# Expert products in another order, the carried decay and the split of the sums on GpSimd

### What is the reference?

```python
D_MODEL = 1024; SEQ = 4096; SSD_HEADS = 16; SSD_HEAD_DIM = 64
SSD_GROUPS = 2; SSD_STATE = 128; SSD_CHUNK = 128
N_EXPERTS = 32; TOP_K_IN_GROUP = 2; D_EXPERT = 256
...
    # ssd_chunked, one direction, per chunk of 128 positions
    a_cs = jnp.cumsum(jnp.moveaxis(da, 2, -1), axis=-1)
    decay_in = jnp.exp(jnp.where(lower, a_cs[..., :, None] - a_cs[..., None, :], -jnp.inf))
    scores = jnp.einsum('bclgn,bcsgn->bcgls', cc, bc)
    y_diag = jnp.einsum('bcgls,bcgrls,bcsgrp->bclgrp', scores, decay_in, xr)
    states = jnp.einsum('bclgn,bcgrl,bclgrp->bcgrpn', bc, decay_to_end, xr)
    def step(carry, inp):
        st, dec = inp
        return carry * dec[..., None, None] + st, carry
    ...
    y_off = jnp.einsum('bclgn,bcgrpn,bcgrl->bclgrp', cc, prev, jnp.exp(a_cs))
...
    # hier_moe, top 2 of 32 experts for each token
    for e in range(N_EXPERTS):
        a = jax.nn.silu(t @ w1[e]) * (t @ w3[e])
        out = out + comb[:, e:e + 1] * (a @ w2[e])
```

### Which lines change?

There are two copies of the scores' tile instead of one. The multiply of the carried state by its decay and the split of the sums are done by GpSimd with the same operations; the multiply stands at the head of GpSimd's work for a chunk, ahead of its wait for the chunk before, and the split in the first chunk of a group, behind the issue of a DMA and the square roots. In the expert stage TensorE takes H(n) in one piece, then T(n+2), Y(n-1), A(n), and VectorE copies A(n) at the end of its step instead of A(n-1) at the start. ScalarE's list in the expert stage is as it was: `exT(n+2)`, then `exS(n)`.

```diff
--- before.py
+++ after.py
@@ -155,6 +155,8 @@
     v_vn, v_gt, v_yT, v_ss, v_fc, v_x1, v_h2, v_rt = sig("v_vn"), sig("v_gt"), sig("v_yT"), sig("v_ss"), sig("v_fc"), sig("v_x1"), sig("v_h2"), sig("v_rt")
     v_ex, v_cmb = sig("v_ex"), sig("v_cmb")
 
+    g_cd = sig("g_cd")
+    g_dt = sig("g_dt")
     g_pro, g_rx, g_ef, g_ln, g_ra = sig("g_pro"), sig("g_rx"), sig("g_ef"), sig("g_ln"), sig("g_ra")
 
     d_c0, d_c1, d_c2, d_sel, d_winx = dsig("d_c0"), dsig("d_c1"), dsig("d_c2"), dsig("d_sel"), dsig("d_winx")
@@ -259,7 +261,7 @@
     RR1 = sb("RR1", [128, 2, 2048], BF16)
     Ef1 = sb("Ef1", [128, 16, 128], BF16)
     Eb = sb("Eb", [128, 16, 128], BF16)
-    scT = sb("scT", [128, 2, 128], BF16)
+    scT = [sb(f"scT{i}", [128, 2, 128], BF16) for i in range(2)]
     carry = sb("carry", [128, 16, 64], F32)
     cbk = sbs("cbk", 2, [128, D], BF16)
     xw = sb("xw", [128, 16, 64], BF16)
@@ -441,7 +443,7 @@
         e.matmul(bank(b)[:, 128:256], lhsT=ones_f, rhs=da, start=True, stop=True).then_inc(*p_dt.up(u, "cum"))
 
     def pe_dtT(e, u):
-        e.wait_ge(*v_dt[u, "sp"])
+        e.wait_ge(*g_dt[u, "sp"])
         b, held = R1.take(("trc", u), v_dt[u, "csT"])
         for w in held:
             e.wait_ge(*w)
@@ -449,7 +451,7 @@
         for c4 in range(CPT):
             ins = e.transpose(out=pb[0:96, c4 * 128:(c4 + 1) * 128], in_=sp3[:, c4].rearrange("p d a h -> p (d a h)"), identity=ident_bf)
         ins.then_inc(*p_dt.up(u, "trc"))
-        e.wait_ge(*v_dt[u, "gp"])
+        e.wait_ge(*g_dt[u, "gp"])
         b, held = R1.take(("trg", u), v_dt[u, "gT"])
         for w in held:
             e.wait_ge(*w)
@@ -697,10 +699,10 @@
 
     def act_scT(e, b):
         k = where["sc", b]
-        if b > 0:
-            e.wait_ge(*v_ef[b - 1, "m", 1])
+        if b > 1:
+            e.wait_ge(*v_ef[b - 2, "m", 1])
         e.wait_ge(*p_chk[b, "sc"])
-        e.activation(out=scT[:].rearrange("p g l -> p (g l)"), in_=bank(k)[:, 0:256], func=AF.Copy).then_inc(*a_sct.up(b))
+        e.activation(out=scT[b % 2][:].rearrange("p g l -> p (g l)"), in_=bank(k)[:, 0:256], func=AF.Copy).then_inc(*a_sct.up(b))
 
     def act_decay(e, b, q, d):
         k = where["dec", b, q, d]
@@ -884,28 +886,6 @@
             e.wait_ge(*g_ef[u - 2])
         e.tensor_tensor(out=w_, in0=bank(k)[:, 128:256], in1=cs, op=ALU.subtract).then_inc(*v_dt.up(u, "w"))
 
-    def dve_dtsplit(e, u):
-        dw = dws[u % 2]
-        dt_, cs, g_, r_, w_ = [dw[:, i, :] for i in (0, 4, 5, 6, 8)]
-        e.wait_ge(*a_dt[u, "g"])
-        e.tensor_tensor(out=g_, in0=g_, in1=cs, op=ALU.subtract).then_inc(*v_dt.up(u, "g"))
-        if u > 0:
-            e.wait_ge(*p_dt[u - 1, "trg"])
-        for src, tile, name in ((cs, sp3, "sp"), (g_, gp3, "gp")):
-            tv = [tile[:, :, :, i, :] for i in range(3)]
-            s4 = src.rearrange("p (c d h) -> p c d h", d=2, h=16)
-            r4 = r_.rearrange("p (c d h) -> p c d h", d=2, h=16)
-            e.wait_ge(*v_dt.last())
-            e.tensor_copy(out=tv[0], in_=s4).then_inc(*v_dt.up(u, name, 0))
-            e.wait_ge(*v_dt.last())
-            e.tensor_tensor(out=r4, in0=s4, in1=tv[0], op=ALU.subtract).then_inc(*v_dt.up(u, name, 1))
-            e.wait_ge(*v_dt.last())
-            e.tensor_copy(out=tv[1], in_=r4).then_inc(*v_dt.up(u, name, 2))
-            e.wait_ge(*v_dt.last())
-            e.tensor_tensor(out=tv[2], in0=r4, in1=tv[1], op=ALU.subtract).then_inc(*v_dt.up(u, name))
-        e.wait_ge(*a_dt[u, "we"])
-        e.tensor_tensor(out=w_, in0=w_, in1=dt_, op=ALU.mult).then_inc(*v_dt.up(u, "wd"))
-
     def dve_dtT(e, u):
         k = where["trc", u]
         if u > 0:
@@ -947,7 +927,7 @@
         if b > 0:
             e.wait_ge(*p_st[b - 1])
         e.wait_ge(*v_xs[b, "x"])
-        e.wait_ge(*v_dt[b // 4, "wd"])
+        e.wait_ge(*g_dt[b // 4, "wd"])
         e.tensor_tensor(out=xw[:], in0=xs[b % 3][:], in1=bcl(dwb(b, 8), [128, 16, 64]), op=ALU.mult).then_inc(*v_xw.up(b))
 
     def dve_ef_add(e, b, g):
@@ -960,16 +940,7 @@
         if g == 0:
             e.wait_ge(*a_sct[b])
         e.wait_ge(*v_ef[b, "a", g])
-        e.tensor_tensor(out=ef[:, hs, :], in0=ef[:, hs, :], in1=bcm(scT[:, g, :], [128, 8, 128]), op=ALU.mult).then_inc(*v_ef.up(b, "m", g))
-
-    def dve_cdec(e, b):
-
-        if b == 0 or b == NCH - 1:
-            return
-        e.wait_ge(*a_cbk[b])
-        e.wait_ge(*v_car.last())
-        e.wait_ge(*a_dt[b // 4, "dc"])
-        e.tensor_tensor(out=carry[:], in0=carry[:], in1=bcl(dwb(b, 9), [128, 16, 64]), op=ALU.mult).then_inc(*v_car.up(b, "d"))
+        e.tensor_tensor(out=ef[:, hs, :], in0=ef[:, hs, :], in1=bcm(scT[b % 2][:, g, :], [128, 8, 128]), op=ALU.mult).then_inc(*v_ef.up(b, "m", g))
 
     def dve_car(e, b):
         if b == NCH - 1:
@@ -980,7 +951,7 @@
             e.wait_ge(*d_tok0[0])
             e.tensor_copy(out=crf, in_=bank(k, 2)).then_inc(*v_car.up(b))
         else:
-            e.wait_ge(*v_car.last())
+            e.wait_ge(*g_cd[b])
             e.tensor_tensor(out=crf, in0=crf, in1=bank(k, 2), op=ALU.add).then_inc(*v_car.up(b))
 
     def dve_yo(e, b):
@@ -1067,7 +1038,6 @@
             dve_hT(e, 1, kp)
         dve_dtda(e, 0)
         dve_dtcs(e, 0)
-        dve_dtsplit(e, 0)
         dve_dtT(e, 0)
         for c4 in range(4):
             dve_xn(e, 2, c4)
@@ -1093,7 +1063,6 @@
             for s in range(4):
                 b = 4 * u + s
                 nxt = b + 1 < NCH
-                dve_cdec(e, b)
                 if s < 3:
                     dve_B(e, b + 1)
                     dve_xs(e, b + 1)
@@ -1112,8 +1081,6 @@
                     dve_ef_add(e, b + 1, 0)
                     if s < 3:
                         dve_ef_mul(e, b + 1, 0)
-                if s == 0 and u + 1 < NT:
-                    dve_dtsplit(e, u + 1)
                 for job in jobs_of(u, s):
                     dve_job(e, job)
                 if u + 3 < NT:
@@ -1144,11 +1111,44 @@
             e.wait_ge(*v_xn[u - 1, c4])
         pool_root(e, stt[:, 8 + c4:9 + c4], stt[:, c4:c4 + 1], D * EPS, 1, u, c4)
 
+    def pool_cdec(e, b):
+
+        if b == 0 or b == NCH - 1:
+            return
+        e.wait_ge(*a_cbk[b])
+        e.wait_ge(*v_car[b - 1])
+        e.wait_ge(*a_dt[b // 4, "dc"])
+        e.tensor_tensor(out=carry[:], in0=carry[:], in1=bcl(dwb(b, 9), [128, 16, 64]), op=ALU.mult).then_inc(*g_cd.up(b))
+
+    def pool_dtsplit(e, u):
+
+        dw = dws[u % 2]
+        dt_, cs, g_, r_, w_ = [dw[:, i, :] for i in (0, 4, 5, 6, 8)]
+        e.wait_ge(*v_dt[u, "w"])
+        e.wait_ge(*a_dt[u, "g"])
+        e.tensor_tensor(out=g_, in0=g_, in1=cs, op=ALU.subtract).then_inc(*g_dt.up(u, "g"))
+        if u > 0:
+            e.wait_ge(*p_dt[u - 1, "trg"])
+        for src, tile, name in ((cs, sp3, "sp"), (g_, gp3, "gp")):
+            tv = [tile[:, :, :, i, :] for i in range(3)]
+            s4 = src.rearrange("p (c d h) -> p c d h", d=2, h=16)
+            r4 = r_.rearrange("p (c d h) -> p c d h", d=2, h=16)
+            e.wait_ge(*g_dt.last())
+            e.tensor_copy(out=tv[0], in_=s4).then_inc(*g_dt.up(u, name, 0))
+            e.wait_ge(*g_dt.last())
+            e.tensor_tensor(out=r4, in0=s4, in1=tv[0], op=ALU.subtract).then_inc(*g_dt.up(u, name, 1))
+            e.wait_ge(*g_dt.last())
+            e.tensor_copy(out=tv[1], in_=r4).then_inc(*g_dt.up(u, name, 2))
+            e.wait_ge(*g_dt.last())
+            e.tensor_tensor(out=tv[2], in0=r4, in1=tv[1], op=ALU.subtract).then_inc(*g_dt.up(u, name))
+        e.wait_ge(*a_dt[u, "we"])
+        e.tensor_tensor(out=w_, in0=w_, in1=dt_, op=ALU.mult).then_inc(*g_dt.up(u, "wd"))
+
     def pool_keep(e, u):
 
         dw = dws[u % 2]
         c0 = S // 128 - 4 - 4 * u
-        e.wait_ge(*v_dt[u, "wd"])
+        e.wait_ge(*g_dt[u, "wd"])
         for dst, i in ((E_F, 7), (W_F, 8), (dec_F, 9)):
             ins = e.tensor_copy(out=dst[:, c0:c0 + CPT, :], in_=dw[:, i, :].rearrange("p (c h) -> p c h", h=32)[:, :, 0:16])
         ins.then_inc(*g_ef.up(u))
@@ -1183,11 +1183,13 @@
             for c4 in range(4):
                 pool_rx(e, u, c4)
             if u == 1:
+                pool_dtsplit(e, 0)
                 pool_keep(e, 0)
         npc = 0
         for u in range(NT):
             for s in range(4):
                 b = 4 * u + s
+                pool_cdec(e, b)
                 e.wait_ge(*a_cv[u, 7]) if s == 0 else e.wait_ge(*v_y[b - 1])
                 if b < 8:
                     e.dma_start(out=wz_d[b * 128:(b + 1) * 128, :], in_=w_in[b * 128:(b + 1) * 128, 0:3072]).then_inc(*d_wzc.up(b))
@@ -1197,6 +1199,8 @@
                         npc += 1
                 if u + 3 < NT:
                     pool_rx(e, u + 3, s)
+                if s == 0 and u + 1 < NT:
+                    pool_dtsplit(e, u + 1)
                 if s == 1 and u + 1 < NT:
                     pool_keep(e, u + 1)
                 if b == NCH - 7:
@@ -2130,19 +2134,15 @@
```

(36 more changed lines are left out.)

### Where does the old version spend its time?

The page is one execution under the profiler, slowest core; times in us unless marked ns, Lnnn a source line. Parts: engine busy times, 40 slices in busy tenths (PEclk is TensorE's granted clock), DMA queues, the critical chain, the costliest instruction groups (busy, mean ns, idle before and its releaser), DMA issues.

```text
span 2200.7 us, 35024 instructions; the slowest of 8 cores (2161.0 to 2200.7 us)
## 1 busy us (share of the span) xinstructions
PE 1643.8 (75%) x10115; PEld 818.9 (37%) x10115; DVE 1370.4 (62%) x2017; ACT 1013.4 (46%) x1610; POOL 662.4 (30%) x949
## 2 busy tenths in 40 slices
PE   0889988889866589888989898988827798897000
PEld 0544444444433234443434343444414344443000
DVE  3247677877863466767666766767534544454777
ACT  4355565555644445555554555555423233332222
POOL 2001001111010112133333233332244444553886
PEclk9977899999997889999999999999859899998555
DMA  9648789977867875587877798963138678877687
GB/s 254 160 99 194 184 209 216 201 168 209 186 123 187 196 198 134 130 139 124 156 124 137 129 137 128 146 142 104 36 93 268 225 263 284 295 268 254 206 274 260
DMA packets 186409, 398.27 MB, mean 181 GB/s; under 512 B 75989, under 2 KB 88025, under 8 KB 180850
## 3 DMA queue, kind: packets, MB, share of 16 engines
q1 hardware_dynamic: 140082, 247.90, 38.0%
q0 software_dynamic: 45856, 147.36, 34.9%
q10 hardware_dynamic: 288, 0.79, 0.1%
HBM read 450.95 MB, written 165.85 MB: 280 GB/s over the span
## 4 chain that ended last, share of the span: by engine, by line
PE 48%; DMA 15%; issue 12%; DVE 11%; POOL 7%; ACT 5%; SPq 1%; DVEq 1%; ACTq 0%; POOLq 0%
PE PS L1421 8%; PE PS L418 7%; DMA wt<-wc_s,IDXW 7%; PE PS L2143 5%; PE PS L473 5%; PE PS L1504 3%; POOL yg L2327 3%; PE PS L1491 3%; PE PS L2164 2%; DMA cs_s<-csT 2%; PE PS L1500 2%; DMA winx<-w_in 2%; PE PS L522 2%; PE PS L523 2%; PE PS L2130 1%
## 5 line engine op out<-in xcount | busy, mean ns | idle before, releaser
L1421 PE MATMUL PS<-wz,hTc 128*128 128x512 bf16 x1536 | 366.8, 382 | 0.2 <-DVE xr L1713 0.2
L2143 PE MATMUL PS<-wt,hsT 128*128 128x512 bf16 x760 | 208.3, 399 | 48.6 <-DMA wt<-wc_s,IDXW 48.4
L2192 ACT ACTIVATE hsT<-PS 128x1024 bf16<-128x1024 bf16 x95 | 97.4, 1025 | 259.2 <-PE PS L2130 248.4
L1421 PEld LDWEIGHTS PS<-wz,hTc 128*128 128x128 bf16 x1536 | 148.5, 99 | 169.8 <-issue 5.7
L418 PE MATMUL PS<-hT,winx 128*128 128x512 bf16 x768 | 195.3, 406 | 15.7 <-ACT Ef L713 11.4
L1921 POOL TENSOR_SCALAR sm<-sm 128x1 f32<-128x1 f32 (+1 forms) x96 | 22.4, 233 | 437.8 <-ACT junk L1604 194.2
L2273 POOL DMA_INDIRECT wt<-wc_s,IDXW x95 | 94.7, 997 | 162.4 <-PE PS L2164 147.5
L1591 ACT ACTIVATE junk<-xr 128x1024 bf16<-128x1024 f32 x32 | 33.9, 1058 | 219.3 <-DVE xr L1713 219.3
L522 PE MATMUL PS<-RR,gT 128*128 128x512 bf16 x256 | 105.7, 413 | 32.5 <-ACT scT L703 19.9
L473 PE MATMUL PS<-pre,dgall 128*128 128x512 bf16 x480 | 117.1, 397 | 11.7 <-DVE pre L847 6.2
L418 PEld LDWEIGHTS PS<-hT,winx 128*128 128x128 bf16 x768 | 75.7, 103 | 119.1 <-issue 65.2
(11 more groups left out here) (295 smaller groups left out, 3726.5 us busy)
## 6 DMA issues: line engine op xcount, KB each, us to landing
wc_s<-w13p POOLq DMA_DIRECT2D x64, 512.0 KB
ys_s<-yst SPq DMA_DIRECT2D x95, 256.0 KB
xin<-x SPq DMA_DIRECT2D x32, 512.0 KB, 6.9
xin<-w_ada SPq DMA_DIRECT2D x32, 512.0 KB, 6.4
wc_s<-w2p POOLq DMA_DIRECT2D x32, 512.0 KB
xr<-x SPq DMA_DIRECT2D x32, 512.0 KB, 6.7
x_s<-xr SPq DMA_DIRECT2D x32, 512.0 KB, 9.8
xc<-x_s SPq DMA_DIRECT2D x32, 512.0 KB, 7.5
```

The source lines that it names most:

```text
L1421: e.matmul(bank(k + n), lhsT=hTc[p % 3][:, kc, :], rhs=wz[:, kc, c0:c0 + 512], start=(kc == 0), stop=False)
L2143: ins = e.matmul(bank(k), lhsT=hsT[i % 3][:, kc, :], rhs=wt[i % NSTR][:, kc * 512:(kc + 1) * 512], start=(kc == 0), stop=(kc == 7))
L2192: e.activation(out=flat(hsT[i % 3]), in_=bank(k).bitcast(BF16), func=AF.Copy).then_inc(*a_ex.up(i, "T"))
```

### What were the times without the change?

| | us |
|---|---|
| median of 3 runs (2212.28 to 2313.79) | 2229.38 |
| the profiled execution | 2202.28 |
| its span on the slowest core | 2200.7 |
| TensorE busy, share of the span | 1643.8 (75%) |
| VectorE busy | 1370.4 (62%) |
| ScalarE busy | 1013.4 (46%) |
| GpSimd busy | 662.4 (30%) |

### Faster or slower?

New time over old: 1.0325, so slower.

The changed kernel took 2295.35 us (median of 10 runs, 2269.22 to 2422.34); the kernel before, run beside it, took 2213.45 us (10 runs). The ratio is 1.0325, 95% interval 1.0268 to 1.0382: slower. In some executions of every kernel here, before and after, some cores run at a lower granted TensorE clock and the time is some per cent longer; ratios and verdicts are of executions without this. The profiled execution has a span of 2273.5 us on its slowest core, 72.8 us over that of before.

What follows compares the result with a forecast made beforehand. The expert loop's chain through TensorE, ScalarE and VectorE was taken to set each tile's step: +70 us there, less 15 us in the backward stage, gave +55 us, so 2285 us, range 2225 to 2335.

Steps and rivals of the forecast that it cites:

- the mechanism: Expert loop: ScalarE's copy for tile n+2, ahead of the SiLU of tile n, can only start after the up products.
- The step of a tile: Expert loop: 2.5 us from up products to A(n), then 2.0 us of TensorE work, 4.5 to 4.6 us a tile.
- The late weights: Expert loop: average tile 3.93 us, 3.15 undisturbed, rest late weights (38.8 us in the stretch); the longer step hides most.
- the sum of the stage: Expert loop: 95 tiles at 4.55 us, 432 us against 373, so +59; with late weights not all hidden, +70 us.
- The backward stage: Backward stage: VectorE rid of 30 multiplies and seven splits, ScalarE's scores copy freed; only 15 us taken back.
- the second place for the scores frees that copy: Backward stage: the second scores buffer frees ScalarE's copy, behind which TensorE waited 19.9 of its 27.7 us.
- The two ways out: Whole kernel: two cases, about 2225 us if the backward stage gives more back, over 2330 us if TensorE's clock falls.
- the backward stage gives back 40 us: Strongest way to no loss: backward stage returns 40 us or more, expert loop loses only 40; time about 2225 us.
- TensorE's granted clock falls in the new gaps: TensorE's granted clock falls in the gaps the new order makes; the time is then over 2330 us.

### Why the prediction came out right, and where its terms were off

The prediction was +55 us (2285 us, slower by over 2% at 0.62). The time was 2295.35 us, inside the range, 82 us over the median before and by the ratio 1.0325 about 72 us. The direction and the mechanism held; that the time came within 10 us of the forecast is in part luck, as the loss was 17 us larger by the ratio and the forecast had started from a median of three runs, 2229.38 us, that ten runs put at 2213.45.

**The main cause.** TensorE got a new order in the expert loop and ScalarE did not. In the new order all eight up products (by w1 and w3) of tile n stand ahead of the transposes of the rows of tile n+2, and the transposes of A(n), the gated result, end the same step. ScalarE's list still has the copy of those rows (1.02 us) ahead of the SiLU of tile n, and the gated product, which A(n) needs, is behind the SiLU. So the SiLU waits for transposes it has no use for. TensorE stands still 1.29 us a tile, and the expert stage takes 467.1 us against 384.1. Two runs show it from both sides: the order alone, put into the kernel before, made the stage 467.7 us and the kernel 64 us slower; and in the changed kernel, the SiLU moved ahead of the copy, and nothing else, brought the stage to 388.2 us and the kernel to 2225.91 us, against 2225.17 before. The Trainium skill says in "PSUM — Partial Sum Buffer", section "Engine vs sequencer instructions", that the queues of ScalarE, VectorE and GpSimd are strictly first in, first out; the trace agrees, as the SiLU sat 1.60 us behind a copy with its input complete.

**The step of a tile, forecast 4.55 us, measured 4.74 at the median and 4.84 in the mean.** The forecast followed one tile from the end of its up products through ScalarE's copy and SiLU, the gated product and the transposes of A to the end of the next up products. The chain was right link by link, but its terms measured 4.88 us in sum for the tile of the timeline, where the forecast had 4.52:

| term | forecast | measured |
|---|---|---|
| from the end of the up products to the copy (transposes and gap, less the overlap) | 0.54 | 0.68 |
| start of the copy to start of the gated product | 1.46 | 1.40 |
| gated product | 0.42 | 0.43 |
| gap to the transposes of A | 0.10 | 0.14 |
| transposes of A and the eight up products, start to end | 2.0 | 2.23 |

The last one is the term that was most off: the up products start 0.34 us behind the start of the two short transposes, where before they started 0.11 us behind them (1852.22 and 1852.11 us). In the records the load of their weights begins at 1854.61 us, behind the transposes' own of 1854.27, and the products at 1854.64; why it doesn't begin sooner is not shown. The same 0.23 us stayed when the SiLU was moved ahead: 3.38 us a tile against 3.15.

**The late weights, a step that missed in size.** The prediction took all that the average step had over the undisturbed one for weights that arrive late (3.93 less 3.15 us, some 65 us in 84 tiles), although the row that it read has 38.8 us of them. Another 8.2 us there are waits for the copy of A, and 668 up products took 398 ns in the mean against 379 at the median, which is an estimated 13 us. It then left 11 us of late weights in the changed kernel. Measured there: 3.3 us or less on seven cores and 11.1 us on one.

So the sum of the stage, forecast +70 us, came to +83 with errors both ways. The mean step was 0.29 us longer than forecast, 27 us over the stage. Against that stand the 11 us of late weights and 4 us because the mean step before was 3.97, not 3.93 us. The rest, 1 to 2 us, is at the two ends of the stage.

**The backward stage, forecast -15 us; the step that failed.** The prediction read that TensorE waited 19.9 us behind the scores' copy and took it that the second place for the scores frees that copy. The row was a single wait, and the copy stood behind a transfer that had nothing to do with its buffer. The chain of the kernel before (core 1; start us, us, what):

```profile
646.56 22.75 DMA cs_s<-csT
...
669.78 0.39 ACT scT L703
```

The chain of the changed kernel (core 4) shows the same place, with the second buffer in it:

```profile
632.91 0.68 SPq L1262
633.68 0.47 SPq L1264
634.24 27.27 DMA cs_s<-csT
661.58 0.24 ACTq L734
661.98 0.39 ACT scT L705
662.50 0.59 PE PS L524
```

The store of the split sums takes 27 us to land; ScalarE, which issues their reload (ACTq), waits for it, and only then comes the copy. TensorE's wait there is still 18.4 us on this core.

What the second place did free is a wait that the prediction did not count: TensorE's transposes of the split sums stood 21.8 us, in seven places, waiting for the scores' copy. The time moved elsewhere. In the changed kernel these transposes wait for GpSimd's split instead, 11.8 us here and 4.3 us at the other sum (TensorE's groups, 150 to 760 us, before on core 1 and after on core 4):

```profile
L458 PE MATMUL PS<-cbf_t,gp 128*48 128x128 bf16 x56 | 5.5, 257 | 21.8 <-ACT scT L703 21.8
```

```profile
L460 PE MATMUL PS<-cbf_t,gp 128*48 128x128 bf16 x56 | 4.9, 237 | 11.8 <-POOL gp L1143 11.8
```

With the second place alone, put into the kernel before, the transposes' wait fell to 1.1 us, a wait of 22 to 34 us appeared ahead of the decay products on six of eight cores, and the kernel measured 1.0006 (0.9946 to 1.0066).

The cores differ, and the kernel's time is that of the slowest. From the profiled executions, per core (TensorE's wait behind the scores' copy, the longest landing of the store, and the start of the last chunk product, us):

| core | 0 | 1 | 2 | 3 | 4 | 5 | 6 | 7 |
|---|---|---|---|---|---|---|---|---|
| wait, before | 12.7 | 19.9 | 20.3 | 13.3 | 20.8 | 12.7 | 19.3 | 13.0 |
| wait, after | 0 | 20.8 | 20.7 | 0 | 18.4 | 0 | 0 | 15.1 |
| store, before | 18.7 | 22.8 | 24.0 | 19.7 | 23.3 | 19.2 | 23.8 | 19.4 |
| store, after | 7.1 | 27.7 | 27.3 | 14.2 | 27.3 | 11.1 | 9.7 | 22.6 |
| last product, before | 738.0 | 752.6 | 737.2 | 723.7 | 744.8 | 731.7 | 742.0 | 729.0 |
| last product, after | 709.3 | 744.4 | 742.7 | 709.9 | 747.3 | 710.6 | 711.8 | 737.9 |

On four cores the store lands soon enough, the wait is gone, and the stage ends 14 to 30 us earlier. On the other four it ends between 8 us earlier and 9 us later, and these four have the longest spans (2259.6 to 2273.5 us against 2246.4 to 2255.2), so little or nothing of the gain reaches the kernel's time (last chunk product of the slowest core: 752.6 us on core 1 before, 747.3 on core 4 after). It is not the second place that removes the wait: with that alone the wait stood on all eight cores (12.4 to 22.6 us), as with TensorE's new expert order alone. In two other kernels with the whole new backward part it was gone on three and on four cores. Why the store lands at such different times is open. The times show no gain either: the changed kernel was 3.25% slower, the kernel with the new expert order alone 2.9%.

VectorE also became less light than its list. It lost 30 multiplies of 1.22 us and seven splits (10 operations each, 18 us in all), 55 us, but its busy time from 150 to 750 us fell only from 420.5 to 401.4 us (core 4). Single groups have grown (core 4 after, 150 to 760 us):

```profile
L943 DVE TENSOR_TENSOR Ef<-Ef,scT 128x1024 bf16<-128x1024 bf16 x64 | 53.5, 847 | 7.3 <-ACT scT L705 1.9 <-DVE Ef L936 0.5
L936 DVE TENSOR_TENSOR Ef<-Ef,Eb 128x1024 bf16<-128x1024 bf16 x62 | 48.1, 776 | 6.2 <-ACT Eb L715 6.0
...
L821 DVE TENSOR_SCALAR xnb<-xin,stt 128x1024 bf16<-128x1024 f32 x20 | 30.4, 1520 | 13.6 <-POOL stt L1106 13.6
```

These operations had means of 691, 690 and 767 ns before, which is 9.9, 5.3 and 15.1 us less: 30 of the 55 us went there. Whether this also kept the stage from becoming shorter is not shown; TensorE was busy 483 of these 600 us before and 485 after.

**The two ways out.** The prediction named two: the backward stage gives back 40 us, and TensorE's granted clock falls in the new gaps. Neither occurred; the clock rose. The windows of core 1, first the kernel before, then the changed one (window, us, busy us of PE, PEld, DVE, ACT and POOL, granted clock, DMA share, GB/s):

```profile
1660.00:1960.00 300.00, 254.25 (x1638) 134.26 (x1637) 149.01 (x232) 101.14 (x148) 146.52 (x147) 0.93 0.79 269
```

```profile
1660.00:1960.00 300.00, 214.81 (x1351) 103.45 (x1349) 116.19 (x195) 80.49 (x124) 122.91 (x123) 0.99 0.66 217
```

### What carries over to other kernels?

A loop that runs over several engines has one order in each engine's list, and these must be skewed alike: whoever moves an operation of one engine checks, for each operation that hands it work, what stands ahead of it in its own list. Write down the chain of one step over all engines with the gaps, and compare it with the work of the busiest engine before moving anything. And read how many times a wait occurred, and what its releaser was itself waiting for, before taking the row as a gain.

### What did the hardware show that was not expected?

- VectorE and GpSimd stop each other. On core 4 of the changed kernel (timeline; start us, us) a VectorE operation (L821) with a median of 0.75 us before took 2.32 us beside a GpSimd multiply, and a bf16 product of 0.69 us took 2.20:

```profile
263.25 0.72 DVE L936 TENSOR_TENSOR Ef<-Ef,Eb 128x1024 bf16<-128x1024 bf16 x1
...
263.39 2.34 POOL L1121 TENSOR_TENSOR carry<-carry,dw 128x1024 f32<-128x1024 f32 x1
...
264.07 2.20 DVE L943 TENSOR_TENSOR Ef<-Ef,scT 128x1024 bf16<-128x1024 bf16 x1
...
279.41 1.89 POOL L1121 TENSOR_TENSOR carry<-carry,dw 128x1024 f32<-128x1024 f32 x1
...
279.54 2.32 DVE L821 TENSOR_SCALAR xnb<-xin,stt 128x1024 bf16<-128x1024 f32 x1 [0.91 <-POOL stt L1106]
```

  They end 0.54 and 0.56 us after the GpSimd operation does (at 265.73 and 281.30; ends on GpSimd are rough, but its next instruction starts at 265.68 and 281.25). That is little less than what each takes alone, as if VectorE had done next to nothing meanwhile. The other way round, the first GpSimd multiply began inside a VectorE product (263.25 to 263.97) and took 2.34 us where its median is 1.90. The Trainium skill, "SBUF — State Buffer", section "SBUF: two separate sides", says that the two engines share a pair of ports as an exclusive lock, held for a whole instruction, against a VectorE operation in a two-port mode or with two inputs in SBUF. These records agree with it.
- The multiply of 128x1024 fp32 with a broadcast factor took 1.97 us on GpSimd (mean of 30) and 1.22 us on VectorE; GpSimd's ten operations of a split ran from 246.37 to 252.70 us, 6.3 us, against 3.4 us on VectorE (635.62 to 639.01) before.
- A stop of TensorE of 1.2 to 1.35 us in every 4.8 us went with a granted clock of 0.99 (of 2.4 GHz), above the 0.93 of the stage before, whose stops for weights were fewer and longer (23 of 2.1 us on average, 48.4 us in all). Behind one of 2.20 us four up products took 1.46 us and the next four 1.80, in place of 1.03 (the lower level is 1.2 GHz). That the length of the stops makes the difference is argued from these two kernels, not tested by itself.
